# A hybrid encoder layer on one core: the places of the weight ring in SBUF, and where ScalarE does the gate exponentials

## The chip, the cores and the metric

The kernel runs on one core of a Trainium2 chip. The metric is the time of one launch in microseconds of device time, the median over several runs. All data are float32; the weights alone are 443 MB, nearly all of them the experts'.

## The reference, cut to what matters

One layer is computed for 256 tokens of width 1024. Its first part (here "the front") is an RMS norm, one input projection, two mixers (a state-space mixer and latent attention), their gated merge and an output projection into the residual stream. Its second part is a mixture of 32 experts, of which each token takes the best four:

```python
logits = (h @ w_router + b_router).astype(jnp.float32)
top_vals, top_idx = lax.top_k(logits, TOP_K)
gates = jax.nn.softmax(top_vals, axis=-1).astype(h.dtype)
...
def expert_block(args):
    xb, e = args
    gu = xb @ w_gate_up[e] + b_gate_up[e]
    glu = jnp.minimum(gu[..., :EXPERT_FF], SWIGLU_LIMIT)
    lin = jnp.clip(gu[..., EXPERT_FF:], -SWIGLU_LIMIT, SWIGLU_LIMIT)
    act = glu * jax.nn.sigmoid(SWIGLU_ALPHA * glu) * (lin + 1.0)
    return act @ w_down[e] + b_down[e]
```

Each expert has 8 MB of `w_gate_up` and 4 MB of `w_down`. The output of each expert is scaled by the token's gate and added to the residual stream.

## The kernel before, in words

**The engines.** Each engine has its own program, written out by hand in `build`, and they meet on semaphores. SyncE (SP) issues all weight loads, TensorE (PE) multiplies, ScalarE (ACT) and VectorE (DVE) take the results out of the eight PSUM banks, GpSimd works in the front alone. An engine does its instructions strictly in the order written.

**The ring.** Expert weights go through a ring of 16 slots of 1 MB, each 8 KB in every one of 128 partitions. Six slots are the tile `raw`, which the front also uses for its weights, and ten are `raw_more`. `raw_more` lies where the front's `arena` was, since the arena's stack is closed before it is allocated. `place(n)` puts load n in slot (n + 6) % 16, so that the ring is filled ten times in `raw_more`, six times in `raw`, and so on. An expert takes twelve loads (eight of gate and up, four of down), the 32 experts 384. The first sixteen are issued in the front; every later one waits on `w_free`, which PE raises when it has read a slot (`gate_up_chunk`, L1542, and `down_slot`, L1564). SP issues them at L407. Tiles are placed in SBUF in the order of the `sb(...)` calls. In the kernel before, `raw` begins at byte 16512 of a partition, which is 128 past a multiple of 256, and `raw_more` at byte 89376, which is 32 past one. A slot is a multiple of 256 bytes, so all slots of a tile share the tile's remainder.

**Routing, between front and experts.** DVE finds each token's best four experts from the logits (`choose`, L1056 to L1068), with minus the largest logit in `tg` (L1063, which raises `top_done`), and the place of each token in its experts' slots (`place_tokens`, L1079, which raises `pick_ready`). Then it works out how many passes are needed (L1098 to L1103, `routed`), waits for the gate exponentials (`top_exp`), normalises them and spreads them into `give` (L1105 to L1111, `give_ready`), and prepares what the first turn needs (L1113 to L1134). ACT ends the norm of the tokens (`normalised`, L757), copies the eight gathered blocks of the first group out of PSUM into `x_` (`gathered`, L719), does the two gate exponentials (L775) and copies the transposed gates (L778). PE gathers the tokens of four experts as eight blocks of products with `pick` (L1529), two blocks ahead of the two products that use them. Among those it does the first half of gate and up of the first expert out of slots 0 to 3 (`first_half_slot`, L1542); ahead of the fourth of these slots stand the waits for `give_ready` and for the eighth gathered block, and the transposes of the gates (L1604):

```python
                if j == 9:

                    pe.wait_ge(give_ready, 1)
                    pe.wait_ge(x_out, KD)
                    for t in range(TT):
                        ins = pe.transpose(psm[:, P * t:P * t + P], give[:, GE - 1, t, :], ident[:, :])
                    ins.then_inc(g_filled, 1)
                first_half_slot(0, -1, j)
            pe.wait_ge(g_out, 1)
            runs = pe.value_load(loadi[0:1, 1:2], min_val=0, max_val=PASSES * EXPERTS)
```

After it PE reads `runs` and goes into the loop over groups of four experts, whose `turn` begins with `turn_gates` (L1580).

**The turns.** In a turn PE multiplies the tokens of one expert with the second half of gate and up, scatters the outputs of the expert before (L1587), multiplies with the first half of down, with the first half of the next expert's gate and up, and with the rest of down. ACT and DVE do the activation between.

Of the kernel before, what the change touches and what calls it, by code (L numbers as in the profile page):

```python
# [23 lines left out]
P = 128  # L24
# [3 lines left out]
KD = D // P  # L28
# [92 lines left out]
def build(nc, x, w_in, w_q_up, w_kv_up, w_ssd_out, w_mla_out, w_o, w_router, w_gate_up, w_down,  # L121
# [4 lines left out]
    with ExitStack() as ctx:  # L126
        def sb(name, shape, dt=F32, where=ctx):
            return where.enter_context(nc.sbuf_tensor(name, shape, dt))
# [2 lines left out]
            return ctx.enter_context(nc.semaphore(name))  # L131


        raw = sb("raw", [P, RAW, SLOT])
        resid = sb("resid", [P, TT, D])
        gffn = sb("gffn", [P, KD])
# [100 lines left out]
        front.close()  # L237


        raw_more = sb("raw_more", [P, RING - RAW, SLOT])  # L240
        x2n = sb("x2n", [P, TT, D])
        x_ = sb("x_", [P, TT * D])
# [117 lines left out]
        def front_slot(n):  # L360
            _, _, kk, _, cols, _ = FRONT_SLOTS[n]
            return raw[:, n % RAW, 0:kk * cols].rearrange("p (k n) -> p k n", k=kk)
# [186 lines left out]
        def _(act):  # L549
# [166 lines left out]
            def gathered(k, G):  # L716

                act.wait_ge(x_filled, G * KD + k + 1)
                act.activation(xT[:, k, :, :].rearrange("p i s -> p (i s)"), px[k % 2][:, 0:GE * CAP],  # L719
                               ACT.Copy, scale=gffn[:, k:k + 1]).then_inc(x_out, 1)  # L720
# [47 lines left out]
            root(1)  # L768
            normalised(1)

            for k in range(KD):
                gathered(k, 0)
            act.wait_ge(top_done, 2)
            for t in range(TT):
                act.activation(tg[:, t, 0:4], top[:, t, 0:4], ACT.Exp, bias=tg[:, t, 4:5],  # L775
                               accum_out=tg[:, t, 5:6]).then_inc(top_exp, 1)
            act.wait_ge(g_filled, 1)
            act.activation(giveT[:, GE - 1, :], psm[:, 0:TOKENS], ACT.Copy).then_inc(g_out, 1)  # L778
            act.wait_ge(routed, 1)
# [36 lines left out]
        def _(dve):  # L816
# [175 lines left out]
            def score_max(n):  # L992

                j, _, hs = SCORES[n]
                src = product(dve, f"S{n}")[:, 0:hs * P * (j + 1)].rearrange("p (h k) -> p h k", h=hs)
                settle(dve.tensor_reduce(nmax[:, n, 0:hs], src, AX.X, ALU.max))
                dve.tensor_scalar(nmax[:, n, 0:hs], nmax[:, n, 0:hs], -SCALE, None, ALU.mult).then_inc(max_done, 1)

            def normalise(n):
                j, _, hs = SCORES[n]  # L1000
                dve.wait_ge(emptied["act"], ORDINAL[f"S{n}"] + 1)
                settle(dve.reciprocal(psums[:, n, 0:hs], psums[:, n, 0:hs]))
                pv = prob[:, n % 3, :].rearrange("p (h k) -> p h k", h=hs)
                dve.tensor_tensor(pv, pv, psums[:, n, 0:hs].unsqueeze(2).to_broadcast([P, hs, P * (j + 1)]), ALU.mult).then_inc(prob_done, 1)
# [712 lines left out]
```

## Time and profile before

| what | value |
|---|---|
| time, median of 3 runs | 1301.79 us (1301.11 to 1302.73) |
| time of the profiled execution | 1299.74 us |
| its span | 1298.0 us |
| PE busy | 1221.3 us, 94% |
| DVE busy | 370.2 us, 29% |
| ACT busy | 229.4 us, 18% |
| moved by DMA | 444.86 MB, 343 GB/s over the span |

The span is what the profiler saw of the program on the core; the 1.7 us beside it are start and end of the launch. The median of the runs is 2.05 us above the profiled execution. PE's busy time holds modelled ends of pipelined matmuls, and a matmul group may count as busy at either clock.

### The profile page before, as it was taken

What the parts mean: (1) busy time and instruction counts of PE and PEld (TensorE: products, weight loads), DVE (VectorE), ACT (ScalarE), POOL (GpSimd) and SP (SyncE); (2) the same over time, 40 slices, a digit from 0 to 9 for tenths busy, and PEclk for the clock granted to TensorE, in tenths of its full rate; (3) what the DMA queues carried; (4) which work ended last, traced back from release to release, by engine and by line L of the source; (5) the groups of instructions that cost most, each with busy time, mean ns of one, the idle gap of its engine ahead of it and who ended that gap; (6) DMA issues with size and microseconds to landing.
All of it is one profiled execution on the core that took longest, in us unless ns stands there. A gap on an engine that the chain in (4) does not pass through costs nothing.

```text
span 1298.0 us, 14496 instructions
## 1 busy us (share of the span) xinstructions
PE 1221.3 (94%) x5145; PEld 493.3 (38%) x5145; DVE 370.2 (29%) x792; ACT 229.4 (18%) x472; POOL 53.0 (4%) x51
## 2 busy tenths in 40 slices
PE   7999989999989999999999999988999999999887
PEld 4854457554523343343233223322422332233222
DVE  1521754221232223322222221322222232223222
ACT  1213225211221121121112001110210121011011
POOL 1001750000000000000000000000000000000000
PEclk9999999999989999999999999999999999999999
DMA  8435330348379999999999999999999999999996
GB/s 280 167 133 186 106 129 10 121 172 346 130 273 421 421 419 421 421 421 422 421 422 420 421 421 422 420 422 420 422 420 422 421 421 421 422 422 421 420 421 288
DMA packets 78139, 444.86 MB, mean 343 GB/s; under 512 B 8800, under 2 KB 11232, under 8 KB 28960
## 3 DMA queue, kind: packets, MB, share of 16 engines
q1 hardware_dynamic: 75568, 443.64, 84.0%
q10 hardware_dynamic: 2544, 0.87, 0.3%
q8 instruction: 15, 0.25, 0.1%
q14 instruction: 12, 0.10, 0.0%
HBM read 443.44 MB, written 1.05 MB: 342 GB/s over the span
## 4 chain that ended last, share of the span: by engine, by line
PE 49%; DMA 24%; SPq 23%; issue 2%; DVE 2%; ACT 1%; DVEq 0%
SPq L407 22%; PE bank L1242 14%; PE bank L1542 12%; DMA raw<-in_w_down 10%; DMA raw_more<-in_w_gate_up 9%; PE bank L1564 6%; DMA raw<-in_w_gate_up 4%; PE bank L1265 3%; PE bank L1529 3%; PE bank L1470 2%; PE bank L1587 2%; PE bank L1573 1%; PE bank L1424 1%; PE bank L1354 1%; PE bank L1334 1%
## 5 line engine op out<-in xcount | busy, mean ns | idle before, releaser
L1542 PE MATMUL bank<-raw_more,x_ 128*64 128x512 f32 x1296 | 306.9, 604 | 16.9 <-DMA raw_more<-in_w_gate_up 16.8
L1242 PE MATMUL bank<-raw,arena 128*128 128x512 f32 (+2 forms) x452 | 187.7, 575 | 2.3 <-DVE arena L891 1.0
L1542 PE MATMUL bank<-raw,x_ 128*64 128x512 f32 x752 | 178.1, 603 | 8.2 <-DMA raw<-in_w_gate_up 8.2
L1542 PEld LDWEIGHTS bank<-raw_more,x_ 128*64 128x64 f32 x1296 | 83.0, 137 | 192.0 <-issue 132.9
L1564 PE MATMUL bank<-raw_more,mid 128*64 128x512 f32 x624 | 145.8, 599 | 8.6 <-DMA raw_more<-in_w_down 7.3
L1143 DVE TENSOR_TENSOR resid<-bank,resid 128x512 f32<-128x512 f32 x132 | 85.0, 686 | 208.3 <-PE bank L1587 208.3
L1242 PEld LDWEIGHTS bank<-raw,arena 128*128 128x128 f32 x452 | 85.3, 190 | 99.2 <-issue 89.0
L1564 PE MATMUL bank<-raw,mid 128*64 128x512 f32 x400 | 93.5, 600 | 12.1 <-DMA raw<-in_w_down 12.1
L1161 DVE TENSOR_TENSOR gu<-bank,bgu 128x512 f32<-128x512 f32 x64 | 44.3, 692 | 208.1 <-PE bank L1573 208.1
L730 ACT ACTIVATE sg<-gu 128x256 f32<-128x256 f32 x64 | 26.6, 415 | 393.9 <-DVE gu L1164 393.9
L1542 PEld LDWEIGHTS bank<-raw,x_ 128*64 128x64 f32 x752 | 46.9, 136 | 106.5 <-issue 80.3
L1134 DVE TENSOR_SCALAR give<-slot_no,posl,gatel 128x128 f32<-128x128 f32 x70 | 20.8, 343 | 231.2 <-PE bank L1580 231.2
L1564 PEld LDWEIGHTS bank<-raw_more,mid 128*64 128x64 f32 x624 | 41.1, 136 | 108.7 <-issue 85.2
L1587 PE MATMUL bank<-ysb,giveT 64*128 64x512 f32 x264 | 74.2, 640 | 1.0 <-ACT ysb L735 1.0
L726 ACT ACTIVATE mid<-bank 128x512 f32<-128x512 f32 x64 | 38.1, 596 | 202.7 <-PE bank L1542 163.8
L1529 PE MATMUL bank<-pick,x2n 128*128 128x256 f32 x256 | 63.8, 392 | 0.2 <-DVE pick L1079 0.2
L1529 PEld LDWEIGHTS bank<-pick,x2n 128*128 128x128 f32 x256 | 45.9, 189 | 30.7 <-issue 25.7
L1564 PEld LDWEIGHTS bank<-raw,mid 128*64 128x64 f32 x400 | 26.3, 136 | 76.8 <-issue 51.8
L719 ACT ACTIVATE x_<-bank,gffn 128x256 f32<-128x256 f32 x64 | 30.3, 473 | 94.1 <-PE bank L1529 94.1
L1573 PEld LDWEIGHTS bank<-ident,mid 128*128 128x128 f32 x256 | 27.4, 140 | 46.9 <-issue 45.4
L1265 PE MATMUL bank<-arena,raw 128*128 128x256 f32 x192 | 41.6, 379 | 0.0
L1573 PE MATMUL bank<-ident,mid 128*128 128x128 f32 x256 | 41.6, 285 | 0.0
(261 smaller groups left out, 707.4 us busy)
## 6 DMA issues: line engine op xcount, KB each, us to landing
raw_more<-in_w_gate_up SPq DMA_DIRECT2D x162, 1024.0 KB, 26.5
raw<-in_w_gate_up SPq DMA_DIRECT2D x94, 1024.0 KB, 26.8
raw_more<-in_w_down SPq DMA_DIRECT2D x78, 1024.0 KB, 26.5
raw<-in_w_down SPq DMA_DIRECT2D x50, 1024.0 KB, 26.8
raw<-in_w_in SPq DMA_DIRECT2D x18, 1024.0 KB, 5.7
raw<-in_w_ssd_out SPq DMA_DIRECT2D x4, 1024.0 KB, 6.2
raw<-in_w_mla_out SPq DMA_DIRECT2D x4, 1024.0 KB, 6.3
raw<-in_w_o SPq DMA_DIRECT2D x4, 1024.0 KB, 11.6
```

What stands on the lines that cost most here:

```text
L407: sp_.dma_start(ring_slot(n), src).then_inc(raw_in[place(n)], 16)
L719: act.activation(xT[:, k, :, :].rearrange("p i s -> p (i s)"), px[k % 2][:, 0:GE * CAP], ACT.Copy, scale=gffn[:, k:k + 1]).then_inc(x_out, 1)
L726: act.activation(gusb[:, hf, :], pgu[hf], ACT.Copy).then_inc(gu_out, 1)
L1143: dve.tensor_tensor(resid[:, t, cols], psc[s] if bank_ is None else bank_, resid[:, t, cols], ALU.add).then_inc(y_added, 1)
L1161: dve.tensor_tensor(gu[:, :, :, :].rearrange("p c a s -> p (c a) s"), pst.rearrange("p (c s) -> p c s", c=8), bias, ALU.add).then_inc(t_re ...
L1242: ins = pe.matmul(o[:, 0:width], src[:, k, P * t:P * t + P], front_slot(s)[:, kk, c0:c0 + width], start=(k == 0), stop=(k == total - 1))
L1265: ins = pe.matmul(o[:, TOKENS * c:TOKENS * c + TOKENS], front_slot(sl)[:, k % 4, cc:cc + P], hT[:, k, :], start=(k == 0), stop=(k == KD - 1))
L1529: ins = pe.matmul(o, x2n[:, t, P * k:P * k + P], pick[:, t, :], start=(t == 0), stop=(t == TT - 1))
L1542: ins = pe.matmul(pgu[hf][CAP * part:CAP * part + CAP, :], xT[:, k, i, :], w[:, a:a + 512], start=(k == 0), stop=(k == KD - 1))
L1564: ins = pe.matmul(psy[CAP * s:CAP * s + CAP, :], actT[:, k, :], w[:, a:a + 512], start=(k == 0), stop=(k == KD - 1))
L1573: ins = pe.transpose(pst[:, P * c:P * c + P], gusb[:, hf, P * c:P * c + P], ident[:, :])
L1587: ins = pe.matmul(to[s], giveT[rows, of, P * t:P * t + P], ysb[rows, :], start=True, stop=True)
```

## The change

It adds `pad`, which allocates a tile that nothing uses, so large that the next tile begins at a multiple of 256 bytes (allocations go in steps of 32 bytes). It is called ahead of `raw` and ahead of `raw_more`. `raw` moves up by 128 bytes and begins at 16640, `raw_more` by 224 bytes and begins at 89600; both are multiples of 256. All other tiles move up with them, those behind `raw_more` to multiples of 256 as well (up to `posl`). And it puts the wait for `top_done` and the two gate exponentials ahead of the eight gathered blocks in ACT's program. Source lines below move by 7 or 8.

```diff
+        def pad(name):
+
+            here = -(-nc.sbuf_base // 32) * 32
+            if here % 256:
+                sb(name, [P, (256 - here % 256) // 4])
+
+        pad("pad_raw")
         raw = sb("raw", [P, RAW, SLOT])
...
+        pad("pad_more")
         raw_more = sb("raw_more", [P, RING - RAW, SLOT])
...
-            for k in range(KD):
-                gathered(k, 0)
             act.wait_ge(top_done, 2)
             for t in range(TT):
                 act.activation(tg[:, t, 0:4], top[:, t, 0:4], ACT.Exp, bias=tg[:, t, 4:5],
                                accum_out=tg[:, t, 5:6]).then_inc(top_exp, 1)
+            for k in range(KD):
+                gathered(k, 0)
             act.wait_ge(g_filled, 1)
```

ACT's queue at the end of routing, before. `x_` takes the gathered blocks, `tg` the exponentials, `giveT` the transposed gates; ACT_TABLE_LOAD is the load of the function table that Exp needs.

```order
L757 ACTIVATE x2n<-resid,stat 128x1024 [waits x2_inv]
L719 ACTIVATE x_<-bank,gffn 128x256 [waits x_filled] x8
L775 ACT_TABLE_LOAD
L775 ACTIVATE tg<-top,tg 128x4 [waits top_done]
L775 ACTIVATE tg<-top,tg 128x4
L778 ACTIVATE giveT<-bank 128x256 [waits g_filled]
L780 TENSOR_LOAD loadi [waits routed]
```

The same stretch of ACT's queue, as changed:

```order
L765 ACTIVATE x2n<-resid,stat 128x1024 [waits x2_inv]
L781 ACT_TABLE_LOAD
L781 ACTIVATE tg<-top,tg 128x4 [waits top_done]
L781 ACTIVATE tg<-top,tg 128x4
L727 ACTIVATE x_<-bank,gffn 128x256 [waits x_filled] x8
L786 ACTIVATE giveT<-bank 128x256 [waits g_filled]
L788 TENSOR_LOAD loadi [waits routed]
```

The table load and the two exponentials now stand ahead of the eight gathered blocks; nothing else moved, and no table load is added. The engine that waits for them is DVE. Its queue at that place is the same before and after, but for the line numbers; before:

```order
L1103 CAST loadi<-load 128x2 [waits dve_step]
L1105 RECIPROCAL tg<-tg 128x2 [waits top_exp]
L1106 TENSOR_TENSOR tg<-tg 128x2x4 [waits dve_step]
L1107 TENSOR_TENSOR give<-give,tg 128x256 [waits dve_step]
L1109 MEMSET give 128x256 [waits dve_step]
L1110 TENSOR_REDUCE gates<-give 128x2x32 [waits dve_step]
L1111 COPY give<-gates 128x4x32 [waits dve_step]
```

L1105 waits for the exponentials, and the copy at L1111 is what PE's transposes at L1604 wait for. The queues of PE, SP and GpSimd are the same before and after as well.

## Rows read from the trace of the kernel before

**Rows 1.** Page, the span in 40 slices: DMA busy tenths, GB/s

```profile
DMA  8435330348379999999999999999999999999996
GB/s 280 167 133 186 106 129 10 121 172 346 130 273 421 421 419 421 421 421 422 421 422 420 421 421 422 420 422 420 422 420 422 421 421 421 422 422 421 420 421 288
```

**Rows 2.** Windows, from routing to the end

```profile
core 0: us, PE busy (x) PEld busy (x) DVE busy (x) ACT busy (x) POOL busy (x), PEclk, DMA share, GB/s
352.30:364.60 12.30, 12.17 (x52) 6.08 (x50) 0.00 (x0) 3.37 (x8) 0.00 (x0) 1.00 0.51 171
364.60:369.10 4.50, 0.00 (x0) 0.00 (x0) 1.85 (x7) 2.33 (x6) 0.00 (x0) 0.81 0.69 235
369.10:373.40 4.30, 4.25 (x11) 1.07 (x11) 3.55 (x16) 1.67 (x2) 0.00 (x0) 0.50 0.00 0
373.40:378.40 5.00, 5.00 (x26) 1.95 (x26) 1.59 (x6) 2.65 (x4) 0.00 (x0) 0.92 0.73 264
378.40:600.00 221.60, 221.60 (x1002) 77.72 (x1004) 63.39 (x143) 36.25 (x70) 0.00 (x0) 1.00 1.01 420
600.00:1262.00 662.00, 620.10 (x2712) 201.66 (x2708) 168.48 (x380) 94.31 (x183) 0.00 (x0) 1.00 1.01 421
1288.20:1298.00 9.80, 3.95 (x18) 1.19 (x16) 2.48 (x4) 0.60 (x1) 0.00 (x0) 0.89 0.26 107
```

**Rows 3.** Waits of PE from 440 to 1240 us: waited, times, longest

```profile
PE bank L1542 <- DMA raw_more<-in_w_gate_up: 14.6, 40, 0.6
PE bank L1564 <- DMA raw<-in_w_down: 12.1, 22, 0.6
```

**Rows 4.** Chain that ended last, from 363 to 378 us: start, us, what

```profile
363.41 1.07 PE bank L1529 x4
364.48 0.02 issue
364.51 0.47 ACT x_ L719
365.00 1.28 ACT L775
366.29 0.68 ACT tg L775 x4
...
369.15 0.69 PE bank L1604 x2
369.84 3.61 PE bank L1542 x8
373.46 0.62 PE bank L1580 x2
```

**Rows 5.** Timeline of ACT, 347 to 372 us

```profile
347.54 1.15 ACT L757 ACTIVATE x2n<-resid,stat 128x1024 f32<-128x1024 f32 x1 [0.65 <-DVE stat L1051]
352.27 0.47 ACT L719 ACTIVATE x_<-bank,gffn 128x256 f32<-128x256 f32 x1 [3.58 <-PE bank L1529]
369.88 0.38 ACT L778 ACTIVATE giveT<-bank 128x256 f32<-128x256 f32 x1 [2.92 <-PE bank L1604]
```

**Rows 6.** Timeline of DVE, 348 to 375 us

```profile
348.68 0.15 DVE L1063 TENSOR_SCALAR tg<-top 128x1 f32<-128x1 f32 x1
351.97 0.17 DVE L1103 CAST loadi<-load 128x2 int32<-128x2 f32 x1
367.00 0.17 DVE L1105 RECIPROCAL tg<-tg 128x2 f32<-128x2 f32 x1 [14.86 <-ACT tg L775]
370.65 2.14 DVE L1134 TENSOR_SCALAR give<-slot_no,posl,gatel 128x128 f32<-128x128 f32 x8
374.43 0.17 DVE L1121 COPY posl<-pos 128x8 f32 x1 [1.64 <-issue]
```

**Rows 7.** Timeline of PE, 361 to 370 us

```profile
361.47 1.94 PE L1542 MATMUL bank<-raw_more,x_ 128*64 128x512 f32 x8
369.15 0.69 PE L1604 MATMUL bank<-ident,give 128*128 128x128 f32 x2 [4.68 <-DVE give L1111]
```

**Rows 8.** Windows in which one part of the ring is filled: raw, raw_more, raw, raw_more

```profile
554.86:567.67 12.81, 12.81 (x59) 6.14 (x56) 2.21 (x6) 2.76 (x6) 0.00 (x0) 1.00 1.01 422
569.76:592.58 22.82, 22.82 (x106) 8.10 (x104) 6.72 (x16) 5.78 (x9) 0.00 (x0) 1.00 1.01 421
594.69:607.50 12.81, 12.81 (x60) 3.93 (x58) 5.62 (x13) 1.42 (x3) 0.00 (x0) 1.00 1.01 422
609.61:632.42 22.81, 22.81 (x106) 7.37 (x104) 6.51 (x15) 2.79 (x6) 0.00 (x0) 1.00 1.01 421
```

**Rows 9.** DMA in 280 to 372 us, 40 slices: GB/s

```profile
GB/s 79 125 424 424 427 427 427 424 420 424 410 427 386 386 410 417 413 18 0 0 0 0 0 0 289 417 207 0 157 413 338 11 0 103 353 264 235 299 118 0
```

## The prediction

> **What bounds the kernel now.** I read the slices of the page first. From the thirteenth slice to the last but one the DMA engines are full at 419 to 422 GB/s, and nowhere else [rows 1]. The windows say the same with sharper edges: from 378.4 us on, the DMA share is 1.01 and the rate 420 to 421 GB/s [rows 2]. PE looks full as well, but from about 600 us it waits for weights in every turn, in the largest row forty times up to 0.6 us [rows 3], and it is idle for 42 of 662 us there [rows 2]. Before 600 us PE works off the sixteen slots that lay ready. So the expert part is a stream of transfers that never pauses, and the time of the kernel is the sum of three pieces: when the stream begins, how many transfers it has times what one takes, and the tail after the last landing. The tail is 9.8 us [rows 2].
>
> The stream has 384 - 16 - 3 = 365 transfers: sixteen are loaded in the front, and the refills of the first three slots run before it, with pauses between (0.51 of the DMA time in 352.3 to 364.6 us [rows 2]). A transfer of 1,048,576 bytes at 421 GB/s takes 2.491 us, all of them 909 us; 378.4 + 909 = 1287, which is where the tail begins. What matters of any change in the expert part is thus only whether it moves the stream's beginning or its rate. Work of PE, ACT or DVE in the turns is covered by at least 42 us of PE's waiting.
>
> **What sets the beginning.** The refill of the fourth slot starts the unbroken stream; PE must have read that slot. The windows show the DMA idle (0.00) from 369.1 to 373.4 us [rows 2]. The chain tells why: the eighth gather ends at 364.48, ACT copies it out until 364.98, and only then loads a table (1.28 us) and does the two exponentials (0.68 us). DVE then spreads the gates, PE transposes them at 369.15 and reads the fourth slot from 369.84 to 373.46 [rows 4]. DVE waited 14.86 us for the exponentials [rows 6], though the logits' maxima were there at 348.68 + 0.15 = 348.83 us. PE stood 4.68 us [rows 7]. After that idle time its granted clock fell: 0.81 in 364.6 to 369.1, 0.50 in 369.1 to 373.4 [rows 2], the lower of the two levels (1.2 GHz). The eight matmuls of the fourth slot took 3.61 us [rows 4], those of the third 1.94 [rows 7].
>
> **Part one, the exponentials ahead of the gathered blocks.** Step by step:
>
> 1. ACT ends the norm at 347.54 + 1.15 = 348.69 and is idle for 3.58 us until the first gathered block at 352.27 [rows 5]. Into this go 1.28 us of table load and 0.68 us of exponentials [rows 4]. If the table load waits for the maxima too, they run from 348.83 to 350.8. The first gather isn't delayed, 1.4 us are left. The eight copies keep their durations. The cost is nothing; without this cover it would be 1.96 us once, on PE's path to the third gather.
> 2. DVE goes on at once after its cast at 351.97 + 0.17 = 352.14 [rows 6] rather than at 367.00. What stands between there and PE's transposes takes 369.15 - 367.00 = 2.15 us, so the gates are ready at about 354.3. The 14.86 us are gone from DVE, under PE's gathers.
> 3. PE's next wait is then the eighth copy. It ends at 364.98; with the 0.1 us of a hand-over PE transposes from 365.05, instead of 369.15: 4.1 us earlier.
> 4. With 0.6 us of idle time instead of 4.68, no more than the longest waits that PE has in the turns at clock 1.00 [rows 2, 3], I take the clock to stay up. The fourth slot then takes 1.9 rather than 3.6 us: 1.7 us more. It is read at 365.05 + 0.69 + 1.9 = 367.65 instead of 373.46.
> 5. What is late next: ahead of the turn PE waits for the copied gates, reads `runs` and branches. ACT's copy takes from 365.78 to 366.2. What reading and branching costs on PE no row shows, as the slow matmuls cover it; below it is nothing, above I take the nearest row, DVE's gap of 1.64 us at the same step [rows 6]. With this the turn can begin at 367.8, 0.2 us after the fourth slot. DVE's other work (L1113 to L1134, up to 372.8 before) moves with the gates and isn't late.
>
> The fourth slot is read 5.8 us earlier, the fifth 5.6 us. From there one refill follows another at the DMA's own pace, so the stream begins **5.6 us** earlier. The bounds are 4.1 us (the clock falls all the same) and 5.8.
>
> **Part two, the ring at multiples of 256 bytes.** It adds and removes no instruction. If it does something, then to the time of a transfer, and this is multiplied by 365. The trace holds two remainders: `raw`, 128 past a multiple of 256 bytes, moves at 422 GB/s, `raw_more`, 32 past one, at 421 [rows 8]. The landings fall in such a pattern through the whole stream, some 22 times each. So the remainder has an effect and it is a quarter per cent, 2.485 against 2.491 us. What separates the two may be the multiple of 64 bytes that only `raw` starts at; remainder 0 is shown by no row. Below, I bound it by nothing at all (0 us), and by a loss of the same step, 0.24% of 909 us, 2.2 us. Above, the nearest row is the highest rate of any slice, 427 GB/s in the loads of the front [rows 9], though these slices are shorter than a transfer: 427 against 421 is 1.4% or 13 us. I take the value nearest to what is measured, that `raw_more` becomes as fast as `raw`: 10 of 16 transfers, 228, by 0.006 us, **1.4 us**.
>
> Here the Trainium skill says more (DMA: Bandwidth & Descriptors, How a descriptor splits into AXI transactions): a transaction starts at a 256-byte boundary, and a descriptor that starts off one fetches the bytes before its start as well, in beats of 32 bytes. By that rule a piece of 8 KB has 260 beats instead of 256 in `raw` and 257 in `raw_more`, and aligning them would be worth an estimated 1.56% and 0.39%, 7.5 us in all. The trace speaks against it in one point: by the rule `raw` would be the slower one by 1.2%, and it is the faster one by 0.2% [rows 8].
>
> The front's loads also move; they land behind PE's work there. I cost them at nothing.
>
> **The sum.** 1299.74 - 5.6 - 1.4 = 1292.7 us for an execution like the profiled one. The median of the runs is 2.05 us above it, and nothing in the change touches that, so the forecast is 1301.79 - 7.0 = **1294.8 us**. A measurement of this kernel can tell about 0.2%, 2.6 us, from no change.
>
> **The rivals.**
>
> A, *a start at a multiple of 256 bytes shortens every piece*. For it: the remainder has an effect at all. Against it: the order of the two remainders. As a mechanism of this kernel: 365 transfers at a rate between what `raw` has and the 427 GB/s of the front's slices, say 425, are 0.95% or 8.6 us shorter instead of 1.4. PE has the room, 42 us. It gives 1301.79 - 5.6 - 8.6 = 1287.6 us. By its count of beats the Trainium skill's page named above would put this case at an estimated 1288.7 us. Chance 0.15.
>
> B, *another wait takes the place of the one removed*. PE comes to the fourth slot earlier, but the clock falls there anyway, or the reading of `runs` and the branches hold the fifth slot, or the alignment is worth nothing. For it: the hand-over from routing to loop holds several waits that the stall has hidden. Against it: rows 4 to 6 leave none longer than 0.6 us. With 1.7 us for the clock, 0.8 for the hand-over and nothing for alignment it gives a gain of 3.1: 1298.7 us. Chance 0.12.
>
> C, *the start of the stream is not what counts*: the DMA rate before and after averages out, or the exponentials gain nothing because SP's issue is late. Against it: the stream's 365 transfers fill 378.4 us to the end to within 1 us. It gives 1301.8 us, less 0 to 2. Chance 0.05.
>
> D, *slower*. All sixteen slots, on all partitions, now start at the same remainder, and writes of the sixteen DMA engines could meet in the same places. Its place is the stream, its price what 365 transfers lose. It decides from 8.2 us on (the 5.6 us of part one plus 2.6): 0.9%, a rate below 417 GB/s. For it: some slices of the front at 410 to 417 GB/s [rows 9]. Against it: ten slots with one remainder and six with another run within a quarter per cent. At 415 GB/s, 1.4% or 13 us, it gives 1301.79 - 5.6 + 13 = 1309.2 us. Chance 0.03.
>
> **How the numbers follow.** The forecast, with 0.65, has its own range of 1292.5 to 1297.5 (part one 4.1 to 5.8, part two -0.2 to 3.5). The whole range takes in A and most of B: 1287.0 to 1298.8. Left out are D, C and the far ends of A, about 0.15. Faster by over 0.2% are the forecast, A and three quarters of B: 0.90. Within 0.2% are the rest of B and C, 0.07. Slower: 0.03.
>
> **What would show it.** In the changed profile ACT's table load for Exp stands at about 349 us, DVE's wait for the exponentials is gone, PE's transposes follow the eighth copy within 0.2 us, the clock has no lower stretch at 367 us, and the DMA share is 1.01 from about 372.8 us. If the stream starts there but the rate in windows of `raw` and `raw_more` is 422 in both, the forecast stands in both parts; a rate of 424 or more is rival A, and one of 417 or less is D. If the clock row still shows 0.50 near 367 us, step 4 failed. The prediction is wrong as a whole if the stream starts earlier and the end doesn't move with it.

## The result, and the profile after

| what | before | after |
|---|---|---|
| median | 1302.15 us (4 runs, 1301.11 to 1302.73) | 1280.72 us (4 runs, 1280.04 to 1283.11) |
| profiled execution | 1299.74 us, span 1298.0 | 1281.22 us, span 1279.5 |

The ratio is 0.984, with a 95% interval of 0.9823 to 0.9857: 21.4 us less. The forecast was 7.0 us less, 1294.8 us, with a range of 1287.0 to 1298.8 us. The direction was right, and the time lies below the range.

The slices of the page, DMA and PE's granted clock among them, to be held against [rows 1]:

```profile
PEclk9999999999999999999999999999999999999999
DMA  8445330249379999999999999999999999999997
GB/s 284 159 146 167 129 132 1 86 143 424 129 267 426 426 427 427 427 428 427 427 428 427 427 428 427 427 428 427 427 428 428 427 427 428 427 427 428 427 427 304
```

In the stream every slice stands at 426 to 428 GB/s where it stood at 419 to 422. The DMA engines were full before and are full after. They move the same bytes, faster.

The windows at the stretches of [rows 2], and the tail behind the last landing:

```profile
core 0: us, PE busy (x) PEld busy (x) DVE busy (x) ACT busy (x) POOL busy (x), PEclk, DMA share, GB/s
352.30:364.60 12.30, 12.11 (x53) 6.49 (x52) 5.98 (x27) 3.31 (x7) 0.00 (x0) 1.00 0.40 147
364.60:369.10 4.50, 3.74 (x17) 1.41 (x15) 0.60 (x2) 1.59 (x3) 0.00 (x0) 1.00 0.77 266
369.10:373.40 4.30, 4.30 (x22) 1.61 (x22) 1.59 (x6) 3.20 (x5) 0.00 (x0) 1.00 0.76 301
373.40:378.40 5.00, 5.00 (x25) 1.55 (x25) 2.08 (x6) 1.01 (x2) 0.00 (x0) 1.00 1.04 406
378.40:600.00 221.60, 221.60 (x1002) 77.74 (x1002) 62.58 (x140) 35.24 (x68) 0.00 (x0) 1.00 1.01 426
600.00:1240.00 640.00, 608.91 (x2673) 199.97 (x2670) 165.00 (x373) 93.88 (x182) 0.00 (x0) 1.00 1.01 427
1269.80:1279.50 9.70, 4.11 (x18) 1.27 (x16) 2.48 (x4) 0.60 (x1) 0.00 (x0) 0.94 0.26 108
```

From 364.6 to 373.4 us the DMA was idle for more than half of the time, and the clock stood at 0.81 and then at 0.50. Now the clock is 1.00 and transfers run. The tail is as long as before (9.7 against 9.8 us).

ACT's timeline at the end of routing, against [rows 5]:

```profile
349.10 1.15 ACT L765 ACTIVATE x2n<-resid,stat 128x1024 f32<-128x1024 f32 x1 [0.65 <-DVE stat L1059]
350.27 1.28 ACT L781 ACT_TABLE_LOAD   x1
...
352.05 0.19 ACT L781 ACTIVATION_READ_ACCUMULATOR tg<-top,tg 128x1 f32 x1
353.82 0.47 ACT L727 ACTIVATE x_<-bank,gffn 128x256 f32<-128x256 f32 x1 [1.59 <-PE bank L1537]
```

The table load and the exponentials fit in the gap ahead of the first gathered block, with 1.59 us to spare. The chain of waits shows what became of the stall, against [rows 4]. The first line is the first gather before, the others are from after:

```profile
351.13 2.83 PE bank L1529 x12
```

```profile
352.68 2.83 PE bank L1537 x12
...
364.96 1.08 PE bank L1537 x4
366.06 0.48 ACT x_ L727
366.54 0.14 issue
366.68 0.41 PE bank L1612 x2
367.09 1.87 PE bank L1550 x8
368.95 0.11 issue
369.06 0.43 PE bank L1588 x2
```

The transposes follow the eighth copy at once, and the fourth slot is read in 1.87 us instead of 3.61. From the first gather (352.68, before 351.13) to the end of the fourth slot it is now 16.28 us and was 22.33: 6.05 us less. In this execution the front itself ended 1.55 us later. I don't put that down to the change: the chains of the other runs below begin the gathers anywhere from 351.09 us (e11) to 354.85 us (e2), and e12, which has the front of the kernel before, begins them at 354.82.

The landings of the ring's semaphores give the time of a transfer more finely than the windows do. I take the first of the sixteen engines to land and average over whole turns of the ring, 420 to 1230 us: 2.4898 us a transfer before, 2.4529 after. That is 0.037 us or 1.5% less, and for 365 transfers 13.5 us. The two terms are 6.05 - 1.55 + 13.5 = 18.0 us of the 18.5 by which the spans differ. The other 0.5 us were not traced.

### The profile page after: what moved, and what is told of

It reads as the page before. It is cut to its first block, busy times and chain, and to the rows that moved or that the text cites. A ratio compares the mean times of both kernels' runs of the same rounds, so it can differ in the third digit from the quotient of the medians.

```text
span 1279.5 us, 14496 instructions
## 1 busy us (share of the span) xinstructions
PE 1218.3 (95%) x5145; PEld 494.7 (39%) x5145; DVE 369.9 (29%) x792; ACT 229.4 (18%) x472; POOL 53.0 (4%) x51
## 4 chain that ended last, share of the span: by engine, by line
PE 54%; SPq 23%; DMA 18%; issue 2%; DVE 2%; ACT 0%; DVEq 0%
SPq L415 23%; PE bank L1550 16%; PE bank L1250 15%; DMA raw_more<-in_w_gate_up 13%; PE bank L1572 6%; DMA raw<-in_w_gate_up 4%; PE bank L1537 4%; PE bank L1273 3%; PE bank L1478 2%; PE bank L1595 2%; PE bank L1581 1%; PE bank L1432 1%; PE bank L1362 1%; PE bank L1342 1%; DVE arena L941 0%
## 5 line engine op out<-in xcount | busy, mean ns | idle before, releaser
L1550 PE MATMUL bank<-raw_more,x_ 128*64 128x512 f32 x1296 | 304.9, 601 | 14.0 <-DMA raw_more<-in_w_gate_up 13.5
```

What stands on the lines that cost most here:

```text
L1550: ins = pe.matmul(pgu[hf][CAP * part:CAP * part + CAP, :], xT[:, k, i, :], w[:, a:a + 512], start=(k == 0), stop=(k == KD - 1))
```

## The experiments

The question was which part of the change gave what, and what it is in the ring's place that a transfer pays for. Theory 1 was formed on the profile after: each piece of 8 KB that starts off a multiple of 256 bytes touches 33 blocks of 256 bytes instead of 32 and pays for that once, whatever the remainder. The runs e1 to e4 share one chip and fifteen runs of the kernel before (median 1302.48 us). The others are one execution each; there the time of a transfer in the profile is what counts, as it repeats to about 0.001 us (2.4898, 2.4894 and 2.4896 in before, e2 and e12, which have the same ring).

### Each half of the change by itself: e1_pads_only, e2_exps_only

e1 takes the changed kernel and puts the exponentials back behind the gathered blocks; e2 is the kernel before with this one move:

```diff
-            for k in range(KD):
-                gathered(k, 0)
             act.wait_ge(top_done, 2)
...
+            for k in range(KD):
+                gathered(k, 0)
```

> The pads alone, the exponentials back behind the gathered blocks. Theory 1 (any start off a multiple of 256 bytes costs each 8 KB piece the same): the rate in the stream is 427 GB/s as in the changed kernel, 365 transfers take 0.037 us less each, 13.6 us less than the kernel before, about 1288.5 us; the wait of 14.9 us for the exponentials and the stretch at clock 0.50 are back. Rival (the stream went faster because it began in another state, with PE nearer behind): the rate is 421 GB/s and the time about 1302 us.

> The exponentials ahead of the gathered blocks, without pads. Theory 1: rate 421 to 422 GB/s in the stream, which begins 5.8 to 6 us earlier: about 1296.3 us. Rival (the earlier start is lost on the way): within 2 us of the kernel before.

Measured: e1 1289.45 us, ratio 0.9897 (0.9866 to 0.9928), 13.0 us less than before. Its stream runs at 2.4529 us a transfer, to four digits that of the changed kernel, although it begins with the old stall. e2 1296.15 us, ratio 0.9957 (0.9937 to 0.9977), 6.3 us less, with 2.4894 us a transfer. The two halves add up to 19.3 of the 21.4 us, within the intervals. The rivals, that the stream went faster because of how it began, or that the earlier start is lost on the way, are out.

The chain of waits of e1 shows the old stall again, in a kernel whose ring is aligned. The fourth slot took 3.02 us here and not 3.61, as the granted clock over it was 0.62 on average, where before it was 0.50:

```profile
368.11 0.47 ACT x_ L727
368.58 0.02 issue
368.60 1.28 ACT L783
...
372.75 0.69 PE bank L1612 x2
373.44 3.02 PE bank L1550 x8
```

### The remainder: e3 to e6, and e11

`pad` gets the wanted remainder as a second argument, else the kernel is the changed one:

```diff
+        def pad(name, rest):
+
+            here = -(-nc.sbuf_base // 32) * 32
+            if (rest - here) % 256:
+                sb(name, [P, (rest - here) % 256 // 4])
+
+        pad("pad_raw", 128)
...
+        pad("pad_more", 128)
```

> The changed kernel with both tiles of the ring 128 bytes past a multiple of 256. Theory 1: 2.485 us a transfer as raw had before, 422 GB/s in all windows: 365 times 0.031 us or 11.3 us more than the changed kernel, about 1292. Rival 2 (multiples of 64 or 128 bytes are as good as 256, and raw was slowed before only by raw_more in the same stream): 427 GB/s and 1281 us. Rival 3 (the rule of beats, cost in proportion to the remainder): 260 beats for 256, 1.6% of 896 us or 14 us more than the changed kernel, 1294.7 us, 420 GB/s; and 0.4% or 3.5 us for a remainder of 32.

> The changed kernel with raw at a multiple of 256 and raw_more 32 bytes past one. Theory 1: the windows of raw run at 426 to 427 GB/s, those of raw_more at 421, and 228 of 365 transfers take 0.037 us more: 8.5 us more than the changed kernel, about 1289 us. Rival 2 (one tile off its place slows the stream as a whole): 421 in both, about 1294.5. Rival 3 (the rule of beats): raw_more at 426 GB/s, 2.2 us more than the changed kernel.

> The changed kernel with raw 64 and raw_more 192 bytes past a multiple of 256. Theory 1 (one more block of 256 bytes is touched by every piece, whatever the remainder): 2.485 us a transfer in both, as at 128, 422 GB/s. Rival 3 (cost in proportion to the bytes before the start): 2 and 6 beats of 32 bytes on 256, so raw_more 1.6% slower than raw, 2.472 against 2.510 us.

> The changed kernel with raw 224 and raw_more 96 bytes past a multiple of 256, both off a multiple of 64. Theory 1 with a second, small cost for a start off a multiple of 64: 2.492 us a transfer in both, as raw_more had at 32, 421 GB/s. Rival 3 (beats): 7 and 3 beats on 256, 2.7% and 1.2% over the aligned 2.453 us.

> The changed kernel with raw 32 and raw_more 160 bytes past a multiple of 256. Theory 1, second step as the runs at 64, 96, 192 and 224 suggest (2.485 us wherever a piece has one more block, 2.492 where its first or last block holds 32 bytes alone): raw 2.492, raw_more 2.485, 421 to 422 GB/s. Rival (a step of its own for starts off a multiple of 64): 2.492 in both.

Measured: e3 1294.14 us (ratio 0.9936, 0.9918 to 0.9954), e4 1289.0 us (0.9901, 0.9864 to 0.9938); e5 1292.77, e6 1294.19 and e11 1292.67 us in one execution each. The time of a transfer by the tile's remainder, as the median over some twenty fillings of the tile in each profile (for the ring as a whole where both tiles are at 0):

| bytes past a multiple of 256 | us a transfer | from |
|---|---|---|
| 0 | 2.453 | after, e1 |
| 64, 128, 192 | 2.484, 2.485, 2.485 | e5, e3 (both tiles), e5 |
| 96, 160 | 2.485, 2.485 | e6, e11 |
| 32, 224 | 2.492, 2.493 | e11, e6 |

A multiple of 256 bytes is enough, 512 is not needed: in the kernel after, `raw` begins at 16640, an odd multiple of 256, and `raw_more` at 89600, which is also a multiple of 512, and in one turn of the ring their windows show 426 and 427 GB/s. The pads move the other tiles in SBUF as well. That it is the ring's own place that counts is seen in e4, e6 and e11, where the two tiles of one kernel, with one set of other tiles, go at different rates.

So there is one step of 0.032 us, 1.3%, between remainder 0 and all others, and a small one of 0.007 us on top at 32 and 224. In e6 I had expected 96 to be slow like 32, for being off a multiple of 64; it isn't. What 32 and 224 share is that the first or the last block of the piece holds 32 bytes alone. e11 was made to test this reading, and its two tiles came out as it says. Cost in proportion to the remainder is out: 192 is as fast as 64.

e4 mixes both in one kernel. Its windows, cut where `raw` (at 0) and `raw_more` (at 32) are filled, as in [rows 8]:

```profile
590.87:603.53 12.66, 12.66 (x60) 4.24 (x60) 4.63 (x10) 1.01 (x2) 0.00 (x0) 1.00 1.01 427
605.47:628.45 22.98, 22.98 (x108) 7.47 (x106) 5.39 (x12) 2.48 (x5) 0.00 (x0) 1.00 1.01 422
630.39:643.06 12.67, 12.04 (x56) 3.71 (x54) 1.07 (x4) 1.47 (x3) 0.00 (x0) 1.00 1.01 428
645.00:667.98 22.98, 20.80 (x90) 5.89 (x92) 5.22 (x11) 2.48 (x5) 0.00 (x0) 1.00 1.01 422
```

427 and 428 stand beside 422 in turns of a single stream: the rate follows the place of the tile that is being filled, and one tile off its place does not slow the other.

The rates do not simply add up, though. The ring as a whole takes 2.4705 us a transfer in e4, where six transfers at 2.453 and ten at 2.492 would give 2.477. By the landings the ten into `raw_more` take 2.492 us each, as expected, and the six into `raw` 2.434 (431 GB/s), 0.019 us less than in the ring that is aligned as a whole. The windows, which go by packets, put the two tiles nearer together, so the landings may shift some time from one tile to the other; the mean of 2.4705 is free of that. Why an aligned tile does better beside another one is open. The 0.032 us of the table is thus the difference between whole rings, and not a fixed price that holds in every mixture.

### The side that counts: e7, e8

The expert weights move 128 bytes on in HBM, in e7 with the ring at multiples of 256, in e8 with the ring 128 past them:

```diff
-        arrays[f"in_{name}"] = a
+        arrays[f"in_{name}"] = np.concatenate([np.zeros(SHIFT, a.dtype), a.reshape(-1)]) if name in ("w_gate_up", "w_down") else a
...
+            args[name] = args[name][SHIFT:].rearrange("(e j p n) -> e j p n", e=EXPERTS, p=P, n=SLOT)
```

> The changed kernel (ring at multiples of 256) with the expert weights 128 bytes further on in HBM, by 32 zeros ahead of them. Theory 1a (what counts is the start of the write in SBUF alone): 2.453 us a transfer, 427 GB/s, span about 1280 us. Theory 1b (any side off a multiple of 256 costs the same, reads as much as writes): 2.485 us or more, 422 GB/s or less, span about 1292. Rival 4 (what counts is that source and destination have the same remainder): also 2.485.

> Source and ring both 128 bytes past a multiple of 256. Rival 4 (only the difference of the two remainders counts): 2.453 us a transfer, 427 GB/s, span about 1280. Theory 1a: 2.485 us, as with the ring alone at 128, span about 1292. Theory 1b with a cost for each side: about 2.517 us, span about 1303.

Measured: e7 1282.94 us and 2.4530 us a transfer; e8 1293.33 us and 2.4845. The place in HBM costs nothing at this shift, although at least one of the two places, 128 bytes apart, must be off a multiple of 256. And it doesn't help to have both sides alike. What counts is where the write starts in SBUF.

### By the piece or by the byte: e9, e10

Each load goes in pieces of 4 KB, two for each partition, by a host layout with the halves of a slot apart:

```diff
-                sp_.dma_start(ring_slot(n), src).then_inc(raw_in[place(n)], 16)
+                sp_.dma_start(halves(n), src.rearrange("h p n -> p h n")).then_inc(raw_in[place(n)], 16)
```

> The changed kernel with each 1 MB load in 4 KB pieces instead of 8 KB (two halves of a slot for each partition), ring at multiples of 256. A piece costs its bytes plus 8 to 9 ns: 16 pieces of 159 ns on each DMA engine, about 2.53 us a transfer, 415 GB/s, span about 1308. It is the base for the next run.

> The same with the ring 128 bytes past a multiple of 256. Theory 1 (a cost for each piece, about 4 ns): twice as many pieces lose twice as much, 0.064 us a transfer over the run before, about 2.595 us, 404 GB/s, span 23 us longer. Rival 5 (a slower fabric for off-place data, in proportion to the bytes): 0.032 us more, 2.56 us, 409 GB/s, span 12 us longer.

Measured: e9 1294.5 us and 2.4906 us a transfer, e10 1320.41 us and 2.5597. My figure for e9 was 0.04 us too high: a packet of 4 KB lasts 159 ns there, but sixteen take 2.4906 us and not 2.54, so consecutive ones overlap a little. The slices of the two pages, e9 first:

```profile
GB/s 281 162 139 180 113 130 1 130 154 367 130 312 420 420 420 421 421 421 421 421 421 421 421 421 421 421 421 421 421 421 421 421 421 421 421 421 421 421 421 300
```

```profile
GB/s 276 176 119 191 127 97 54 74 204 307 160 364 409 409 409 410 410 410 410 410 410 410 410 410 410 410 410 410 410 410 410 410 410 410 410 410 410 410 410 288
```

The wrong place costs 0.069 us a transfer here and 0.032 with pieces of 8 KB. An engine moves sixteen pieces for a transfer instead of eight: 4.3 and 4.0 ns a piece. The two runs differ in nothing but the place of the ring. So the cost goes by the piece; the rival, by the byte, had 0.032 for both.

### The clock: e12_clock_only

The kernel before, with products for PE ahead of the wait for the gates:

```diff
+                    for n in range(18):
+                        pe.matmul(pst[:, 0:TOKENS], x2n[:, n % TT, 0:P], pick[:, n % TT, :], start=True, stop=True)
                     pe.wait_ge(give_ready, 1)
```

> The kernel before, with the exponentials where they were, and 18 products that nobody uses in PE's wait of 4.7 us ahead of the fourth slot. If it is the idle time after which the clock falls, the granted clock stays 1.00 and the fourth slot takes 1.87 instead of 3.61 us; it is read about 1.7 us earlier after the eighth gather. Rival (the clock falls at that time whatever PE does): 0.50 near 367 us and 3.6 us again.

The windows over the place of the old stall, and the chain of waits:

```profile
364.60:369.10 4.50, 4.50 (x21) 2.53 (x21) 0.00 (x0) 1.64 (x4) 0.00 (x0) 1.00 0.68 242
369.10:373.40 4.30, 4.30 (x22) 3.78 (x21) 2.46 (x9) 1.54 (x5) 0.00 (x0) 1.00 0.54 229
373.40:378.40 5.00, 4.90 (x24) 2.86 (x22) 3.04 (x15) 1.35 (x2) 0.00 (x0) 1.00 0.00 0
```

```profile
367.10 1.06 PE bank L1529 x4
368.16 7.77 PE bank L1602 x36
375.93 0.22 PE bank L1606 x2
376.15 1.87 PE bank L1542 x8
```

The clock stayed at 1.00, and the fourth slot took 1.87 us, right behind 8 us of work at the place of the old stall. But I had made the filling too long: each float32 product stands in the trace as two, 36 for 18, and they lasted 7.77 us where the wait is 4.7. The fourth slot was read at 378.0, 23.2 us after the first gather against 22.33 without it, and the time, 1304.48 us in one execution (1303.23 for the kernel before on the same chip), is no better; that part of my expectation missed. So the run shows that the clock fell for PE's idle time, and not that the 1.7 us can be had alone.

## Why the prediction was wrong

**What bounds the kernel** was right. In the profiles 18.0 of the 18.5 us are the beginning and the rate of the stream. PE's waits for weights are still there after; the largest row of PE's waits from 440 to 1220 us, of the kernel after:

```profile
PE bank L1550 <- DMA raw_more<-in_w_gate_up: 11.8, 30, 0.5
```

**Part one** was right in its mechanism and somewhat small. Steps 1 to 3 stand in ACT's timeline and the chain. In step 4 the clock stays up, and e12 shows that it was the idle time after which it fell. To the end of the fourth slot the forecast was 5.8 us and the chain gives 6.05; e2 measured 6.3 for the whole (3.0 to 8.2 by its interval), against 5.6. Step 5, the hand-over, costs 0.11 us ahead of the turn instead of 0.2; the second difference is that the first transposes take 0.41 us rather than the 0.69 that I left in the sum, because they no longer run at the lower clock.

**Part two** is where the prediction failed. The step is "I take the value nearest to what is measured, that `raw_more` becomes as fast as `raw`", 1.4 us of the sum. e1 measured 13.0 us for the pads alone, and the time of a transfer makes it 13.5. The premise behind it was that the remainder has an effect and that `raw`, at a multiple of 64, has the best of it. Both tiles were on the slow side of the one step that matters, 2.485 and 2.492 against 2.453, and the difference between them that I extrapolated from, 0.007 us, is another, five times smaller effect. The upper bound of 13 us, from the front's slices at 427 GB/s [rows 9], was almost exactly the true value, and with it the sum would have been 1283.2 us. The range cut it off: I let it end at 1287.0, just below rival A. The forecast's own range took part two as -0.2 to 3.5 us, and for these ends I had given no row, against bounds of -2.2 and 13 worked out from rows; added up, its upper end is 1297.9 and not 1297.5.

**Rival A** (0.15) was the case that came true: a start at a multiple of 256 bytes shortens every piece. I priced it at 425 GB/s, 8.6 us, and it runs at 427, 13.5 us. I held against it that `raw` was faster than `raw_more`. This spoke against one formula for it only, cost in proportion to the bytes before the start, and not against the step at 256.

The Trainium skill (DMA: Bandwidth & Descriptors, How a descriptor splits into AXI transactions) has transactions start at 256-byte boundaries. The runs agree with the boundary: 0 is apart from the seven others that were tried. Its beats for the bytes ahead of the start would have made 192 cost three times what 64 does, and e5 has 2.485 against 2.484 us. The page puts the cost on bytes fetched; here the side that reads, shifted in e7, made no difference, and the side that writes did. The 7.5 us that the prediction estimated from it for this change stand against some 13.

**Rivals B, C and D** did not come. The alignment wasn't worthless, and the hand-over held no hidden wait (B). The end moved with the beginning, 6.3 us in e2 (C). And at one remainder for all sixteen slots the rate rose (D).

The rest of the difference, 21.4 us by the medians against 6.3 + 13.0, is no larger than the intervals leave room for, and was not pursued. That a piece off its place touches one block of 256 bytes more fits every row of the table, but is a reading of it. Why such a piece takes 4 ns more, and in which part of the path, stays open: packets of 8 KB last 309 ns nearly all in the aligned profile, and 309 to 321 ns in the others, but no run looks inside one.

## What to carry to other kernels

In a kernel that lives on a stream of weights, look early at the byte at which each destination tile starts, modulo 256. Small constants allocated ahead of it decide this by accident, and two pads of 128 and 96 bytes were worth 1% here; with pieces of 4 KB instead of 8 there was twice as much in it (0.069 against 0.032 us a transfer). Two values of a parameter that differ little say nothing about a third: where a rule names a threshold that no row has crossed, the bound belongs in the range whole. And what an in-order engine computes for another one goes ahead of the work that merely follows, if there is a gap that takes it.

## What was unexpected of the hardware

- The start of a write in SBUF, 0 against anything else past a multiple of 256 bytes: 2.453 against 2.485 us a megabyte, 4 ns for each piece of 8 KB and 4.3 ns for one of 4 KB. A remainder of 32 or 224, with 32 bytes alone in the last or first block: 0.9 ns more a piece. The place in HBM, shifted by 128 bytes: nothing.
- Halving the pieces with an aligned ring costs 0.038 us a transfer (2.453 to 2.491), about what the wrong place costs with whole ones.
- In a ring with six slots at a multiple of 256 and ten 32 bytes past one, a transfer took 2.4705 us on average, less than the 2.477 that the two rates give on their own (e4).
- Idle PE costs more than its idle time: after 4.7 us the next eight products took 3.61 us instead of 1.87 in the kernel before, and 3.02 in e1, where fewer of them fell into the lower clock.
